# Eight-core hybrid attention, pooling and expert block: the eight pairs of ranks of each half of the picks are taken in another order

**Profiler page.** One profiled execution on the slowest core, in us unless ns is written; L12 is line 12 of the kernel. 1 busy time (PEld: TensorE's weight loads), 2 busy tenths in 40 slices (PEclk: granted clock), 3 DMA queues, 4 the chain that ended last, 5 costly groups with the idle time before them and its releaser, 6 DMA issues.

```text
span 836.1 us, 5768 instructions; the slowest of 8 cores (820.7 to 836.1 us)
## 1 busy us (share of the span) xinstructions
PE 575.9 (69%) x2328; PEld 195.4 (23%) x2328; DVE 230.2 (28%) x409; ACT 61.9 (7%) x155; POOL 127.3 (15%) x132
## 2 busy tenths in 40 slices
PE   2866678897877667767666876777755547767565
PEld 0311233343422212122112221222211112222221
DVE  1000010111000000000010000127838677779854
ACT  0200010011000000000000000101001100111100
POOL 0000000000000000000000000001316465667530
PEclk9899899999998999999988899999887789899779
DMA  9999999999999999999999999999999999998993
GB/s 282 338 337 334 345 341 345 342 346 331 342 345 346 344 344 342 342 346 335 347 340 347 345 343 343 348 342 339 342 332 332 327 304 296 313 323 284 338 322 133
DMA packets 33450, 275.20 MB, mean 329 GB/s; under 512 B 11905, under 2 KB 12161, under 8 KB 12425
## 3 DMA queue, kind: packets, MB, share of 16 engines
q1 hardware_dynamic: 14992, 207.63, 72.7%
q0 software_dynamic: 18432, 67.21, 24.5%
HBM read 341.32 MB, written 0.52 MB: 409 GB/s over the span
## 4 chain that ended last, share of the span: by engine, by line
DMA 78%; PE 12%; issue 7%; DVE 2%; POOL 1%; SPq 0%; ACT 0%; POOLq 0%; DVEq 0%
DMA slot_pair<-stream 60%; PE bank L391 7%; DMA home_keys<-down,expert 4%; DMA slot_pair<-up,up_rows 4%; DMA slot_pair<-down,expert 4%; PE bank L466 3%; DMA home_xn<-down,expert 3%; DMA home_query<-down,expert 3%; PE bank L652 1%; DVE products_b L1048 1%; DVE dots L1048 0%; PE h_rows L641 0%; POOL slot_pair L374 0%; POOL home_keys L360 0%; DVE x L1073 0%
## 5 line engine op out<-in xcount | busy, mean ns | idle before, releaser
L391 PE MATMUL bank<-slot_pair,cond_rep 128*64 128x512 f32 x768 | 208.7, 692 | 106.9 <-DMA slot_pair<-stream 106.9
L652 PE MATMUL bank<-slot_pair,diag 128*64 128x512 f32 x480 | 125.0, 678 | 74.8 <-DMA slot_pair<-up,up_rows 74.7
L391 PE MATMUL bank<-slot_pair,h_t 128*64 128x512 f32 x448 | 114.7, 662 | 37.6 <-DMA slot_pair<-stream 36.4
L391 PEld LDWEIGHTS bank<-slot_pair,cond_rep 128*64 128x64 f32 x768 | 59.0, 156 | 249.5 <-issue 129.9
L360 POOL DMA_INDIRECT home_xr<-down,expert x6 | 6.1, 1012 | 580.8 <-DVE expert L1022 577.7
L652 PEld LDWEIGHTS bank<-slot_pair,diag 128*64 128x64 f32 x480 | 42.2, 156 | 157.3 <-issue 152.3
L374 POOL DMA_INDIRECT slot_pair<-up,up_rows x64 | 63.2, 988 | 82.3 <-PE bank L652 44.8
L391 PEld LDWEIGHTS bank<-slot_pair,h_t 128*64 128x64 f32 x448 | 34.0, 150 | 113.6 <-issue 69.1
L831 DVE TENSOR_TENSOR small<-h_rows,vec 128x8 f32<-128x8 f32 x8 | 1.0, 165 | 170.4 <-PE h_rows L410 170.4
L391 PE MATMUL bank<-slot_pair,m_t 128*64 128x512 f32 x128 | 32.6, 657 | 13.9 <-DMA slot_pair<-stream 13.2
L466 PE MATMUL bank<-slot_pair,h_t 128*128 128x512 f32 x64 | 27.7, 594 | 2.6 <-DMA slot_pair<-stream 2.6
(11 more groups left out here) (179 smaller groups left out, 352.4 us busy)
## 6 DMA issues: line engine op xcount, KB each, us to landing
slot_pair<-stream SPq DMA_DIRECT2D x97, 2048.0 KB, 32.9
xr<-x_rows SPq DMA_DIRECT2D x1, 1024.0 KB, 13.7
pool_wt<-pool_w SPq DMA_DIRECT2D x1, 1024.0 KB, 36.2
keys<-keys_t SPq DMA_DIRECT2D x1, 1024.0 KB, 33.6
slot_pair<-up,up_rows POOLq DMA_INDIRECT x64, 17.3
vec<-vec_in SPq DMA_DIRECT2D x1, 488.5 KB, 3.8
slot_pair<-down,expert POOLq DMA_INDIRECT x22, 23.0
out<-x SPq DMA_DIRECT2D x1, 256.0 KB, 2.0
```

Source lines behind the costliest of these rows:

```text
L391: mm = pe.matmul(bank[b][h * T:(h + 1) * T, :], lhs(cc), w[:, c, h, :], start=(cc == 0 and not opened), stop=(cc == 2 * count - 1))
L652: mm = pe.matmul(bank[g][h * T:(h + 1) * T, :], lhs, rows[:, h * BANK:(h + 1) * BANK], start=first, stop=last)
```

**Old kernel.**

- time, median of 3 runs: 834.92 us (834.57 to 836.4)
- time of the profiled execution: 837.88 us
- its span, slowest core (core 2): 836.1 us
- spans of the cores 0 to 7: 820.7, 832.0, 836.1, 830.2, 829.0, 832.3, 835.5, 834.6 us
- TensorE, VectorE busy, share of the span: 69%, 28%
- DMA in the chain that ended last: 78%
- read from HBM: 341.32 MB, 409 GB/s over the span

**Task.**

```python
def peer_ffn(h, w_query, sub_keys, expert_down, expert_up):      # cut
    sv, si = lax.top_k(s, PEER_TOPK)                              # 16 of 128 keys, twice
    cand = sv[:, :, 0, :, None] + sv[:, :, 1, None, :]            # 256 candidates a head
    top, pos = lax.top_k(cand, PEER_TOPK)                         # sorted, rank 0 first
    idx = jnp.take_along_axis(cidx, pos, axis=-1)
    gate = jax.nn.softmax(top, axis=-1)
    def block(args):
        u = expert_down[ib]
        a = jnp.einsum('td,thkd->thk', hb, u)
        act = jax.nn.gelu(a, approximate=False) * gb
        vv = expert_up[ib]
        return jnp.einsum('thk,thkd->td', act, vv)
```

**Modification.** The list that gives each group its slot is changed; the number of gathers, their buffers, the lead of three groups, the picks that VectorE sums, and the set of rows that are fetched stay. The first line below is the whole change; the functions and the list of gathers that use it are the same before and after.

```diff
-SLOT_OF = [3, 6, 4, 0, 5, 2, 7, 1, 5, 3, 4, 6, 7, 2, 0, 1]
+SLOT_OF = [5, 3, 6, 0, 4, 2, 7, 1, 6, 1, 7, 3, 5, 0, 4, 2]
```

**Estimate beforehand.** The core's DMA was taken to bound the lookup. About 3 us won in the hole and about 1 to 2 us at the end summed to 4.5 us less: 830.5 us, range 824.5 to 836.5.

**After the run.** About level: a run takes 0.3% more time than it did.

| | before | after |
|---|---|---|
| median time | 834.99 us (832.75 to 844.51, 22 runs) | 838.25 us (835.67 to 841.36, 22 runs) |
| ratio | | 1.003, 95% interval 1.0017 to 1.0043 |
| the profiled execution: time, span of its slowest core | 837.88 us, 836.1 us | 835.67 us, 833.9 us |

The change makes the kernel slower, by 0.17 to 0.43%. The ratio and its interval are estimated from all the runs; it is not the quotient of the two medians, which lie 3.3 us (0.39%) apart. The two profiled executions stand the other way round: the one of before is 2.9 us above its median, the one after is the fastest of its 22.

A forecast was written before the change was run, and what follows sets the result against it.

The forecast's parts named there:

- The DMA limits the lookup: Lookup from 560 us on: the core's DMA is the limit, moving 84.80 MB at 307 GB/s against 330 to 350.
- Low slots are heavy: Lookup gathers: low slots hold most of about 8,200 fetched rows; slot 7 loads the DMA little, slot 0 fully.
- The change can only win back lost DMA time: Whole lookup: the reorder moves no bytes in or out, so it can only win back DMA time lost.
- The hole at 740 to 780 us is won, 3 us: Adjacent light groups let VectorE limit and DMA run short; alternating them wins 3 us of 3.8 us lacking.
- Lighter last groups save 1 to 2 us: Closing chain, waiting 23.03 and 11.97 us for up rows: lighter last groups save about 1 to 2 us.
- The danger is in the middle: Middle groups: heavy slots 0 and 1 bring down rows late, VectorE's dots slip, giving 839 us; chance of slower 0.17.

The follow-up runs named there:

- the old second half: Only the first eight slots changed (5 3 6 0 4 2 7 1) against the kernel before, last eight kept; 847.73 us, ratio 0.9997 (0.9975 to 1.0019).

**Why the prediction was wrong.**

Forecast was 830.5 us, 4.5 us faster. Measured is a median of 838.25 us against 834.99, 3.3 us slower, or 2.5 us by the ratio of all runs (1.003, interval 1.0017 to 1.0043).

**The main cause.** The new order puts a light group, slot 4, before the last one. Its up rows are what the DMA has to do while the last four up gathers can't be issued yet, and with few of them it runs dry. That gap costs more than the new order wins in the middle. Two exchanges show it. With only the last eight places changed, the ratio to the kernel before was 1.0025 (1.0007 to 1.0044); exchanging in that order just slot 4 with the heavy slot 0 ahead of it took the loss away (ratio to the kernel before, on another chip, 0.999, 0.9972 to 1.0008). And putting slot 4 before the last in the kernel before, in exchange for slot 0, made a loss of 0.33% (0.18 to 0.49%).

That slot 4 is the lighter one can be estimated from the trace: with the packets of the gather queue taken in order of their start, the up gathers of the group before the last hold about 295 rows of 8 KB out of 512 before and 206 after, mean of eight cores. Those 90 rows are 0.7 MB, about 2 us at 340 GB/s.

The place where it happens is seen on core 3, whose two profiled spans are nearly the same, 830.2 us before and 829.9 us after. GpSimd's issue of the last group's four up gathers, before (start us, busy us, instruction, idle before it and what ended that):

```profile
808.82 0.99 POOL L374 DMA_INDIRECT slot_pair<-up,up_rows  x1 [8.65 <-PE bank L652]
810.48 0.99 POOL L374 DMA_INDIRECT slot_pair<-up,up_rows  x1 [0.67 <-issue]
812.19 0.99 POOL L374 DMA_INDIRECT slot_pair<-up,up_rows  x1 [0.73 <-DVE h_rows L1060]
813.45 0.99 POOL L374 DMA_INDIRECT slot_pair<-up,up_rows  x1 [0.27 <-issue]
```

and after:

```profile
809.84 0.99 POOL L374 DMA_INDIRECT slot_pair<-up,up_rows  x1 [9.71 <-PE bank L652]
812.74 0.99 POOL L374 DMA_INDIRECT slot_pair<-up,up_rows  x1 [1.92 <-PE bank L652]
814.46 0.99 POOL L374 DMA_INDIRECT slot_pair<-up,up_rows  x1 [0.73 <-PE bank L652]
815.72 0.99 POOL L374 DMA_INDIRECT slot_pair<-up,up_rows  x1 [0.27 <-issue]
```

With 8 up buffers and 4 gathers a group, the last group reuses the buffers of the group two before, and waits 8.65 and 9.71 us for TensorE to have summed it. In both kernels that wait is there; what differs is how much is in flight meanwhile. The windows of core 3 over it (window, length, busy us of PE, PEld, DVE, ACT, POOL; PEclk, DMA share, GB/s), before:

```profile
803.00:806.00 3.00, 1.43 (x4) 0.58 (x6) 2.36 (x6) 1.05 (x5) 0.00 (x0) 0.50 0.99 336
806.00:809.00 3.00, 3.00 (x12) 0.99 (x10) 0.00 (x0) 0.22 (x1) 0.18 (x1) 0.74 0.97 339
809.00:812.00 3.00, 3.00 (x16) 1.01 (x14) 2.35 (x1) 0.00 (x0) 1.80 (x2) 1.00 0.86 281
812.00:815.00 3.00, 2.01 (x10) 0.51 (x8) 2.17 (x1) 0.00 (x0) 1.98 (x2) 1.00 1.00 361
815.00:818.00 3.00, 1.08 (x6) 0.14 (x2) 2.19 (x2) 0.00 (x0) 0.00 (x0) 1.00 0.97 298
```

and after:

```profile
803.00:806.00 3.00, 0.70 (x2) 0.32 (x4) 2.55 (x6) 0.85 (x4) 0.00 (x0) 0.50 0.66 254
806.00:809.00 3.00, 3.00 (x10) 1.04 (x8) 0.00 (x0) 0.42 (x2) 0.00 (x0) 0.50 0.47 191
809.00:812.00 3.00, 3.00 (x10) 0.88 (x9) 2.07 (x1) 0.00 (x0) 0.99 (x1) 0.61 0.54 169
812.00:815.00 3.00, 3.00 (x16) 1.07 (x14) 2.77 (x3) 0.00 (x0) 1.53 (x2) 1.00 0.69 213
815.00:818.00 3.00, 3.00 (x16) 1.07 (x14) 2.88 (x2) 0.00 (x0) 1.43 (x2) 1.00 0.71 216
```

Before, the DMA stays at 0.86 to 1.00 through the wait; after, it falls to 0.47. The DMA view of these 15 us gives 4.84 MB before and 3.13 MB after: 1.7 MB less, 5 us at 340 GB/s. The two spans of this core are nearly equal all the same, so this pair of executions shows the gap and not its price. By the kernel's list of gathers the up rows of the group before the last are all that is issued behind those that TensorE waits for. By the Trainium skill ("DMA: Bandwidth & Descriptors", section "Two DMAs through the same engine are not ordered"), descriptors within one queue of one DMA engine start in order; no run here shows the order inside the queue by itself.

The gap is there on all eight cores. From the last up gather of the group before the last to the first of the last group, the DMA idles 0.4 of 8.8 us before and 3.5 of 8.9 us after (means of the eight cores, worked out from the DMA share in that stretch). With slot 4 put there in the kernel before it is 3.1 of 8.6 us. With slot 0 put back there in the change's second half it is 1.4 of 6.0 us. In that last order the wait itself is shorter too, with the light slot 4 now in the group that is waited for, so that exchange alone doesn't separate the two; the one in the kernel before does, as its wait keeps its length.

Point by point:

- *The DMA limits the lookup.* Right outside two stretches, the hole (740 to 780 us, where the DMA share on core 2 was 0.93) and the last 28 us: in the rest of 600 to 800 us the DMA of a core idles only 1.0 + 1.4 + 0.1 us before, mean of the eight cores.
- *Low slots are heavy: a gather of slot 7 loads the DMA little, one of slot 0 fully.* Right in direction. By the same count of packets the up gathers of slot 0 fetch about 290 of 512 rows, so not fully, and those of slot 7, where it was put last, about 103.
- *The change can only win back lost DMA time.* This was wrong as a limit. The change moves no bytes in or out, but it can also lose DMA time that was used. The idle time from 600 us on, mean of the eight cores, went from 16.7 to 19.1 us.
- *The hole at 740 to 780 us is won, 3 us.* Right in direction, and somewhat too large: idle time there fell from 2.8 to 0.8 us, and from 3.2 to 1.0 us on another chip with only the last eight places changed. The three slices (308, 228 and 295 GB/s) lie at 746 to 767 us, not at 753 to 774 as the forecast had it. That VectorE limited there was not tested by itself: on core 2 it is about as busy after the change, 36.95 of 40 us against 37.35, while the DMA share rose from 0.93 to 0.99.
- *Lighter last groups save 1 to 2 us.* This step failed. Idle time from 800 us on rose from 11.4 to 14.9 us. I read the waits for up rows in the chain, 23.03 and 11.97 us on core 2, as time that shrinks with the bytes of the last groups. The last part did shrink: from the first up gather of the last group to the end it took 21.8 us before and 19.8 us after, mean of the eight cores. But the wait ahead of it did not (8.8 and 8.9 us), nor did the landing of the group two before the last on core 2 (23.03 and 24.49 us), and in that wait the DMA now idles 3.5 us in place of 0.4. The forecast put nothing down for this. Bytes that were moved while the engines waited anyway are now moved earlier, where the DMA is nearly full.
- *The danger is in the middle: heavy slots 0 and 1 at the fourteenth and tenth place bring down rows late and make VectorE's dot products slip.* For slot 1 this is not what happened: with it kept there and only the fourteenth and fifteenth group exchanged the loss was gone. For slot 0 that exchange alone wouldn't tell, as it moves that slot too; but the kernel before with slot 4 put before the last loses as much without slot 0 at the fourteenth place.

The hole and the end seem to draw on the same bytes. An order with the old heavy end, slots 2, 0 and 1, and the light groups spread better ahead of it gained nothing (ratio 1.0004, 0.9983 to 1.0026): its hole came earlier, 4.3 us of idle time from 700 to 780 us against 4.1 us with the old second half. That bytes kept for the end are missing in the middle is how I read it; it wasn't tried apart from the order.

What stays open: how much the last group's own weight is worth. With the lightest slot, 7, put last and the heavy slot 1 before it, the mean span of the cores rose by 1.5 us, while the slowest core's ratio was 1.0004 (0.9983 to 1.0026). There the DMA idles little in the wait, 1.2 of 5.7 us, but more behind the last group's first gather, 13.2 us against 11.0 to 12.0 us in the other orders; so a light last group can cost as well, and the weight of the last two groups together is a reading that these runs don't exclude. And in the windows above TensorE's granted clock is 0.50 and 0.61 from 806 to 812 us after, 0.74 and 1.00 before. That is a matter of core 3: over the wait of each core the mean granted clock of the eight is 0.62 before and 0.60 after. What slower products add to the gap was not measured by itself.

**What to carry to other kernels.**

When one engine or queue limits a stage and the work is only reordered, count its idle time, in the middle and in the closing chain, before and after. No order tried here beat the first one beyond the noise; those that did not lose kept bulky transfers for the moments in which the closing chain leaves the queue empty. Which gathers those are is found from the buffer ring: look at what the last issue waits for, and at what is in flight while it waits. A wait for a DMA in the chain is no measure of that DMA's bytes: see first whether the transfer was slow or stood behind others.

**What the runs showed of the hardware that was not expected.**

The DMA's idle time in the last 12 us before each core's end differs little between the eight traces: 9.2 us before, 8.7 us after, 9.0 to 9.5 us in five of the six experiments and 10.1 us with slot 7 last (means of the eight cores, from windows of 4 us counted back from each core's end). Most of what the order changes lies ahead of that: from 28 to 12 us before the end the DMA idles 2.1 us before, 6.2 us after, 4.0 us with the fourteenth and fifteenth group of the change exchanged and 5.5 us with slots 0 and 4 of before exchanged. And the time of the slowest of eight cores scatters so much (832.75 to 844.51 us for one kernel) that a difference of 0.3% was seen better in the mean of the cores and in the idle time than in one profiled span.
